# A decoder layer on eight cores: keys, own tokens and gain brought into place by TensorE, and the FFN's first weight slots given out in halves

## The chip, the cores and the metric

One Trainium2 chip, all 8 of its cores. Every core runs the same program on its own inputs, without talking to the others: it computes 64 of the 512 positions of the output. The metric is the device time of the slowest core in microseconds.

## The reference, cut to what matters

One hybrid decoder layer over 512 positions of width 1024, batch 1, in float32:

```
mod = silu(c) @ w_ada + b_ada;  sh_m, sc_m, gt_m, sh_f, sc_f, gt_f = split(mod, 6)
h = rmsnorm(x, g_mix) * (1 + sc_m) + sh_m
qa, ka, va, qb, kc, vc, ksl, vsl, kwn, vwn, gl = split(h @ w_in)
o_a = moba_attention(qa, ka, va)                  # 8 heads, block-selected keys
k_cmp, v_cmp = compress(kc, ...), compress(vc, ...)   # 32-position windows, stride 16, MLP
o_b = nsa_attention(qb, k_cmp, v_cmp, ksl, vsl, kwn, vwn, sigmoid(gl))   # 8 heads, 2 KV groups
x = x + gt_m * (concat(o_a, o_b) @ w_out)
h = rmsnorm(x, g_ffn) * (1 + sc_f) + sh_f
gate, up = split(h @ w_gu)                        # 2 x 2816 columns
x = x + gt_f * ((silu(gate) * up) @ w_down)
```

All softmaxes but the compressed branch's add a relative-position bias; queries and keys are normalised per head.

## The kernel before, in words

Everything is one function, `layer` (line 77). Each of the five engines has an instruction stream written out by hand in its own block, and semaphores order them: SP (line 319) issues nearly all weight loads, GpSimd or POOL (399) the `ada_l` weights and small moves, ScalarE or ACT (454), VectorE or DVE (679), TensorE or PE (979). A stream is worked strictly in order, so an instruction that waits holds up everything behind it on its engine, and a DMA issue that waits holds up the queue of its engine.

**Stages.** Each core holds all 512 tokens of x transposed in `xs`, rolled so that its own 64 tokens stand last (`OWN`).

1. *Start.* Sums of squares, the row scale `rsb` (L1016 is its matmul, L483 its evacuation), and the modulation of the first norm: `rows(e)` (L990) multiplies silu(c) with tile `ada_e[e]`, `columns(e)` (L997) turns the result. `prepare(kk)` scales x, and h is kept as a sum of two reduced-precision parts, `hhi` (ScalarE, L490) and `hlo` (VectorE, L719), as the weights are: `w_high(w)` (L479) and `w_low(w)` (L726) split each weight row `wraw` into `whi` and `wlo`.
2. *Three phases of key and value projections*, 8 weight rows each (w = 0 to 23), three passes per product (L1029, L1050); `s_pw` counts the rows TensorE is done with. Phase 1 gives `kc` and `vc`, transposed, in banks 0 and 1, and the MoBA keys; phase 2 the other NSA keys and values, with `queries(kk)` (L1040), `gates()` and the key transposes `turn_keys` (L1090) between its rows; phase 3 the MoBA values, with the compression MLP `hidden(j)` (L1171) and `compressed()` between them.
3. *The later modulations.* 32 tiles `ada_l` of 512 KB are loaded by GpSimd (`late(h)`, L422) into four half slots of `ring_a`, for h = 4 to 7 into other places. VectorE adds them up in `acc_l` (L741, L744; `s_lc` counts them), and `reduce_late(v, bank)` (L1139) sums over partitions into a bank, which `mod_late` (L754, L757) writes to its place. L757 multiplies `1 + sc_f` by `gff`, the gain g_ffn repeated over 64 partitions, loaded by ACT's queue at L493.
4. *Compression input.* ScalarE copies banks 0 and 1 to `kcE` at L506 with even and odd positions apart. Four DMAs on POOL's queue (L434) bring `kcE` from (group g on partitions 64g, parity r) to `Kst` with parity on the partition halves. GpSimd adds the position embedding (L445), which gives `R`, the stationary operand of `hidden`; `R` is first used in phase 3. Before R, GpSimd issues `near_in(0)` and `late(8)` to `late(10)`; `late(11)` and on stand behind it.
5. *Attention*, 12 tiles of logits over three engines (`scores`, `logits`, `expo`, `turn`, `pt_evac`), with `late(22)` to `late(27)` between them, then the output projection `project`, and x1 = gate times projection plus the core's own tokens `xof`, which ACT's queue loads at L634 within the attention.
6. *FFN*: 24 gate/up tiles and 11 down-projection tiles, up to 1 MB each, matmuls at L1294 and L1314.

**The order around the change.** SP issues in the order written at lines 319 to 397: pairs of a `main` tile (`ada_e`, `wq`, `w1`, `wo`; four slots, each freed by `s_used`) and one or two key/value rows (`keyval`, freed by `s_wlo`), then the 35 FFN tiles by `ffn(f)`. Their places are given out by `order_f`: z0 to z3, c0, c1, m0 to m2, n0 to n2, w0 to w3 (the slots of `main`), a0, a1 (`ring_a`), then the same again as TensorE frees them. The first use of a kind waits: z for `s_pw` = 24 (ringz lies on the memory of `hhi` and `hlo`: z0 on rows 0 to 3 of `hhi`, z1 on rows 4 to 7, z2 and z3 likewise on `hlo`), c for `s_kc` (compression done), m for `s_pvA`, n for `s_pvB` (the two attention groups done), w for `s_used`, a for `s_lc`. The gates in the code before:

```
order_f = [(k, i) for k, n in (("z", 4), ("c", 2), ("m", 3), ("n", 3), ("w", 4), ("a", 2)) for i in range(n)]
...
                elif i == 0:
                    sp.wait_ge(*dict(z=(s_pw, N_KV), c=(s_kc, 1), m=(s_pvA, 1), n=(s_pvB, 1))[kind])
```

`xof` lies on the memory of `buf4` before the change and on that of `gff` after it.

Of the kernel before, what the change touches and what calls it, by code (L numbers as in the profile page):

```python
# [76 lines left out]
def layer(nc, xT, xo, cols, shc, oneh, rel, off, gain, ada_e, ada_l, wkv1, wkv2, wq, w1, wo, gu0, gu1, dn,  # L77
# [5 lines left out]
    with ExitStack() as top:  # L83
# [29 lines left out]
        gff = sb("gff", [P, HALF])  # L113
# [18 lines left out]
        xof = sb("xof", [P, HALF])  # L132
# [71 lines left out]
        s_par, s_shc, s_rel, s_gl, s_w2, s_xo, s_off, s_gff, s_bvd, s_kstin = map(  # L204
            sem, "par_in shc_in rel_in gl_in w2_in xo_in offs_in gff_in bias_dram kcv_moved".split())
# [8 lines left out]
            sem, "eps_set pool_init silc_done pre_done gv_done bv_psum bv_sbuf xsq xsq_added xss_psum xstd xrec xrs_psum xrs"  # L214
# [185 lines left out]
        def _(pool):  # L400
# [54 lines left out]
        def _(act):  # L455
# [224 lines left out]
        def _(dve):  # L680
# [749 lines left out]
```

## Time and profile before

| | us |
|---|---|
| median of 2 runs | 269.71 (268.91 to 270.51) |
| the profiled execution's own time | 269.23 |
| its span, slowest core (core 1) | 267.4 |
| spans of the 8 cores | 264.2 to 267.4 |
| granted TensorE clock, mean by core | 0.971 to 0.986 |

The span runs from the first to the last instruction of a core; 1.8 us of the execution's time lie around it. Times inside the profile count from the span's start. PE is TensorE's matmuls, PEld its weight loads, DVE VectorE, ACT ScalarE, POOL GpSimd, SP SyncE, and a q behind a name means the engine's sequencer, which issues DMAs. The page's slices are 40 equal parts of the span, each digit the busy share in tenths. Of the DMA queues q1 is SP's, q10 ACT's and q0 POOL's; all share 16 DMA engines. "us to landing" is the time from issue to the last byte.

### The profile page before, as it was taken

How to read it: one execution, taken by the hardware profiler on the slowest of the kernel's cores; microseconds unless marked ns; L12 is line 12 of the kernel's file. 1: busy time of each engine (PE TensorE's matmuls, PEld its weight loads, DVE VectorE, ACT ScalarE, POOL GpSimd, SP SyncE). 2: the span in 40 equal slices, each digit the busy share in tenths (PEclk: the TensorE clock that was granted, in tenths of full speed). 3: DMA queues.
4: the chain of work that ended last, by engine and by line, in shares of the span. 5: the costliest groups of instructions: out<-in, count | busy, mean ns of one | idle time of the engine just before them, and what ended most of it. 6: DMA issues, size and time to landing. Idle time of an engine off the chain costs nothing.

```text
span 267.4 us, 3327 instructions; the slowest of 8 cores (264.2 to 267.4 us)
## 1 busy us (share of the span) xinstructions
PE 228.5 (85%) x1280; PEld 134.8 (50%) x1280; DVE 121.1 (45%) x223; ACT 88.3 (33%) x174; POOL 32.0 (12%) x57
## 2 busy tenths in 40 slices
PE   2268999999999999899997994994899999687574
PEld 0056777667854588566784652441333334344342
DVE  0535677767551968536936979704701000100002
ACT  4523223322741086639427555341200000000000
POOL 6004000000518104000210101100000000000000
PEclk9999999999999999999999999998699999979999
DMA  6999999999999999999999999999999999999961
GB/s 165 301 342 338 310 348 330 348 303 332 328 269 343 332 324 348 324 337 349 314 314 297 337 331 338 341 347 349 344 341 336 349 326 319 341 327 353 352 207 44
DMA packets 18512, 84.73 MB, mean 317 GB/s; under 512 B 2443, under 2 KB 3116, under 8 KB 12608
## 3 DMA queue, kind: packets, MB, share of 16 engines
q1 hardware_dynamic: 12552, 65.42, 74.1%
q0 software_dynamic: 5120, 18.17, 20.5%
q10 hardware_dynamic: 824, 0.92, 1.2%
q8 instruction: 10, 0.16, 0.3%
q14 instruction: 6, 0.05, 0.1%
HBM read 83.64 MB, written 0.33 MB: 314 GB/s over the span
## 4 chain that ended last, share of the span: by engine, by line
PE 44%; DMA 39%; DVE 10%; ACT 3%; issue 3%; SPq 1%; DVEq 0%
PE ps L1294 14%; DMA main<-dn_dram 12%; DMA wraw<-wkv_dram 9%; PE ps L1029 9%; DMA main<-ada_e_dram 9%; DMA ring_a<-ada_l_dram 5%; DMA xs<-xT_dram 4%; PE ps L1040 3%; PE ps L1050 3%; PE ps L1224 3%; PE ps L990 2%; DVE acc_l L744 2%; PE ps L1101 1%; PE ps L1128 1%; DVE L L888 1%
## 5 line engine op out<-in xcount | busy, mean ns | idle before, releaser
L1029 PE MATMUL ps<-whi,hhi 128*128 128x512 f32 x96 | 40.2, 419 | 1.2 <-ACT VB L581 1.2
L1029 PE MATMUL ps<-wlo,hhi 128*128 128x512 f32 x96 | 37.7, 392 | 0.0
L1029 PE MATMUL ps<-whi,hlo 128*128 128x512 f32 x96 | 37.6, 391 | 0.0
L744 DVE SCALAR_TENSOR_TENSOR acc_l<-ring_a,silc,acc_l 128x1024 f32<-128x1024 f32 x24 | 30.7, 1281 | 7.8 <-DMA ring_a<-ada_l_dram 7.2
L479 ACT ACTIVATE whi<-wraw 128x512 fp32r<-128x512 f32 (+1 forms) x20 | 14.3, 713 | 35.8 <-DMA wraw<-wkv_dram 23.2
L1029 PEld LDWEIGHTS ps<-whi,hhi 128*128 128x128 f32 x96 | 18.1, 189 | 12.0 <-issue 6.1
L422 POOL DMA_DIRECT2D ring_a<-ada_l_dram x28 | 15.2, 548 | 73.8 <-DVE acc_l L744 48.8
L726 DVE TENSOR_TENSOR wlo<-wraw,whi 128x512 fp32r<-128x512 f32 (+1 forms) x20 | 15.9, 794 | 10.8 <-ACT whi L479 10.7
L1029 PEld LDWEIGHTS ps<-whi,hlo 128*128 128x128 f32 x96 | 18.1, 188 | 4.2
L1029 PEld LDWEIGHTS ps<-wlo,hhi 128*128 128x128 f32 x96 | 18.2, 190 | 3.1
L968 DVE TENSOR_TENSOR actn<-ps,sil 128x512 f32<-128x512 f32 (+1 forms) x3 | 1.9, 646 | 37.6 <-ACT sil L672 37.6
L1294 PE MATMUL ps<-ringz,xof 128*64 128x512 f32 (+1 forms) x64 | 14.5, 606 | 0.7 <-ACT xof L665 0.7
L975 DVE TENSOR_TENSOR h<-ps,mod 128x256 f32<-128x256 f32 x2 | 0.8, 420 | 30.5 <-PE ps L1314 30.5
L624 ACT ACTIVATE PT<-ps 128x512 f32<-128x512 f32 x12 | 7.1, 597 | 15.0 <-PE ps L1110 15.0
L672 ACT ACTIVATE sil<-ps 128x512 f32<-128x512 f32 (+1 forms) x3 | 1.7, 562 | 29.6 <-PE ps L1294 29.6
L990 PE MATMUL ps<-main,silc 128*32 128x256 f32 x128 | 10.3, 447 | 1.4 <-DMA main<-ada_e_dram 0.9
L1110 PEld LDWEIGHTS ps<-shp,L 128*128 128x128 f32 x48 | 5.3, 141 | 11.4 <-DVE L L904 7.2
L1110 PE MATMUL ps<-shp,L 128*128 128x128 f32 x48 | 7.4, 281 | 4.2 <-DVE L L904 3.4
L1314 PE MATMUL ps<-main,actT 128*64 128x256 f32 x64 | 7.8, 385 | 3.6 <-DMA main<-dn_dram 3.6
L1314 PE MATMUL ps<-ringm,actT 128*64 128x256 f32 x48 | 7.4, 465 | 3.3 <-DMA ringm<-dn_dram 3.3
L490 ACT ACTIVATE hhi<-buf,sh 128x512 fp32r<-128x512 f32 x8 | 5.8, 725 | 11.3 <-DVE buf L716 11.3
L1294 PEld LDWEIGHTS ps<-ringz,xof 128*64 128x64 f32 x64 | 4.8, 153 | 9.2 <-issue 8.1
(185 smaller groups left out, 368.3 us busy)
## 6 DMA issues: line engine op xcount, KB each, us to landing
ring_a<-ada_l_dram POOLq DMA_DIRECT2D x28, 512.0 KB, 12.5
main<-ada_e_dram SPq DMA_DIRECT2D x8, 1024.0 KB, 22.4
main<-wq_dram SPq DMA_DIRECT2D x4, 1024.0 KB, 23.3
main<-w_dram SPq DMA_DIRECT2D x4, 1024.0 KB, 21.0
main<-wo_dram SPq DMA_DIRECT2D x4, 1024.0 KB, 15.1
ringz<-gu_dram SPq DMA_DIRECT2D x4, 1024.0 KB, 16.7
main<-gu_dram SPq DMA_DIRECT2D x4, 1024.0 KB, 24.0
main<-dn_dram SPq DMA_DIRECT2D x4, 1024.0 KB, 33.1
```

The lines of the kernel that those rows point to most:

```text
L422: pool.dma_start(late_slot(h), ada_l[h]).then_inc(late_sem(h)[0], 16)
L479: nc.scalar.activation(split(0, w), raw_slot(w), ACT.Copy).then_inc(s_whi, 1)
L726: TT(split(1, w), raw_slot(w), split(0, w).bitcast(F32), ALU.subtract).then_inc(s_wlo, 1)
L744: ins = STT(acc_l[:, :], w_, s_, acc_l[:, :], ALU.mult, ALU.add)
L990: mm = MM(MISC[q:q + 32, 256:512], view(silc[:, k:k + 1], [[0, 32]]), main[:, main_slot(e), 256 * k:256 * k + 256], start=(k < 4), stop=(k ...
L1029: mm = MM(bank[:, :], H[h][:, kk, P * t:P * t + P], split(p, w)[:, c0:c0 + 512], start=(kk == 0 and i == 0), stop=(kk == KD - 1 and i == 2))
L1040: mm = MM(Q_BANK[64 * a:64 * a + 64, :], ho[:, kk, :], main[:, main_slot(I_Q + j), c:c + HALF], start=(kk == 0), stop=(kk == KD - 1))
L1050: mm = MM(ps[b][:, :], split(w, kk)[:, P * b:P * b + P], H[h][:, kk, :], start=(kk == 0 and i == 0), stop=(kk == KD - 1 and i == 2))
L1110: mm = nc.tensor.transpose(T_BANK[t % 2][:, P * j:P * j + P], L[:, t % 4, P * j:P * j + P], ident)
L1224: mm = MM(O_BANK[64 * a:64 * a + 64, :], mixT[:, kk, :], main[:, main_slot(j), c:c + HALF], start=(kk == 0), stop=(kk == KD - 1))
L1294: mm = MM(ps[1 + 2 * (s % 2) + b][64 * a:64 * a + 64, 0:w], h2T[:, kk, :], f_slot(f)[:, c:c + w], start=(kk == 0), stop=(kk == KD - 1))
L1314: mm = MM(Y_BANK[b][64 * a:64 * a + 64, 0:256], actT[:, i, :], f_slot(f)[:, c:c + 256], start=(i == 0), stop=(i == N_HID - 1))
```

## The change

- The four moves `Kst`<-`kcE` go. ScalarE writes the half of each bank that is on its right partitions straight into `Kst` and the other half into a smaller `kcE`; TensorE swaps the partition halves of `kcE` through bank 5 (`exchange_keys`, after row 9 of phase 2), ScalarE evacuates it, and GpSimd copies the few wrapped-around columns and builds R, now behind `late(11)`.
- The load of `xof` goes. TensorE transposes the core's own columns of `xs` into bank 6 behind `rows(1)`, ScalarE evacuates them behind the first `hhi` row.
- The gain comes as two rows of 2 KB; TensorE spreads them over the partitions in bank 3 within `reduce_late(V_SCF)`, VectorE copies that out and then multiplies by it, and `scores(1)` waits for the copy.
- The places z0 and z2 are given out first, at `s_pw` = 20, then c0, c1, then z1 and z3 at `s_pw` = 24.
- SP issues rows 8 and 9 ahead of `wq` tile 0; the second bias row, `next_offset(1)`, then comes right behind that tile.

The diff, cut to its core:

```diff
-        order_f = [(k, i) for k, n in (("z", 4), ("c", 2), ("m", 3), ("n", 3), ("w", 4), ("a", 2)) for i in range(n)]
+        order_f = [("z", 0), ("z", 2), ("c", 0), ("c", 1), ("z", 1), ("z", 3)]
+        order_f += [(k, i) for k, n in (("m", 3), ("n", 3), ("w", 4), ("a", 2)) for i in range(n)]
...
+            keyval(KD)
+            keyval(KD + 1)
             for j in range(4):
                 mainw(I_Q + j)
                 if j == 0:
                     next_offset(1)
-                keyval(KD + 2 * j)
-                keyval(KD + 2 * j + 1)
+                else:
+                    keyval(KD + 2 * j)
+                    keyval(KD + 2 * j + 1)
...
+                elif kind == "z":
+                    sp.wait_ge(s_pw, N_KV if i % 2 else 2 * KD + 4)
                 elif i == 0:
-                    sp.wait_ge(*dict(z=(s_pw, N_KV), c=(s_kc, 1), m=(s_pvA, 1), n=(s_pvB, 1))[kind])
+                    sp.wait_ge(*dict(c=(s_kc, 1), m=(s_pvA, 1), n=(s_pvB, 1))[kind])
...
-            pool.wait_ge(s_ev1, 2)
-            for g in range(2):
-                for r in range(2):
-                    pool.dma_start(Kst[64 * r:64 * r + 64, g, :, :], kcE[64 * g:64 * g + 64, r, :, :]
-                                   ).then_inc(s_kstin, 16)
             pool.wait_ge(s_bvd, 64)
             near_in(0)
-            for h in range(8, 11):
+            for h in range(8, 12):
                 late(h)
-            pool.wait_ge(s_kstin, 64)
+            pool.wait_ge(s_ev1, 3)
+            nc.gpsimd.tensor_copy(Kst[:, :, :, SEQ // 2:KW], Kst[:, :, :, 0:KW - SEQ // 2]).then_inc(s_R, 1)
+            pool.wait_ge(s_R, 1)
...
-            act.dma_start(gff[:, :], gain).then_inc(s_gff, 16)
+            act.wait_ge(s_mcol, KD)
+            for a in range(2):
+                act.dma_start(grow[64 * a:64 * a + 1, :], gain[a:a + 1, :]).then_inc(s_gff, 16)
...
+                if kk == 0:
+                    act.wait_ge(s_bvp, 2)
+                    nc.scalar.activation(xof[:, :], ADA[:, :], ACT.Copy)
...
-                for at, n in ((0, SEQ // 2), (SEQ // 2, KW - SEQ // 2)):
-                    i = nc.scalar.activation(kcE[:, :, b, at:at + n],
-                                             ps[b][:, 0:2 * n].rearrange("p (m r) -> p r m", r=2), ACT.Copy)
+                for g in range(2):
+                    h = slice(64 * g, 64 * g + 64)
+                    e = ps[b][h, :].rearrange("p (m r) -> p r m", r=2)
+                    nc.scalar.activation(Kst[h, g, b, 0:SEQ // 2], e[:, g, :], ACT.Copy)
+                    i = nc.scalar.activation(kcE[h, b, :], e[:, 1 - g, :], ACT.Copy)
...
+            act.wait_ge(s_glp, 2)
+            for g in range(2):
+                h = slice(64 - 64 * g, 128 - 64 * g)
+                i = nc.scalar.activation(Kst[h, g, :, 0:SEQ // 2],
+                                         KEX_BANK[h, :].rearrange("p (b m) -> p b m", b=2), ACT.Copy)
+            i.then_inc(s_ev1, 1)
             w_high(KD + 5)
...
-            act.dma_start(xof[:, :], xo).then_inc(s_xo, 16)
...
-                    dve.wait_ge(s_gff, 16)
-                    STT(modl(v), bank[:, :], 1.0, gff[:, :], ALU.add, ALU.mult).then_inc(s_modl, 1)
+                    nc.vector.tensor_copy(modl(v), GAIN_BANK[:, :]).then_inc(s_modl, 1)
+                    dve.wait_ge(s_modl, 2)
+                    STT(modl(v), bank[:, :], 1.0, modl(v), ALU.add, ALU.mult).then_inc(s_modl, 1)
...
             rows(1)
+            for kk in range(KD // 2):
+                for a in range(2):
+                    k = kk + KD // 2 * a
+                    mm = MM(ADA[64 * a:64 * a + 64, P * kk:P * kk + P], xs[:, k, OWN], ident, start=True, stop=True)
+            mm.then_inc(s_bvp, 1)
...
+                if v == V_SCF:
+                    pe.wait_ge(s_gff, 32)
+                    pe.wait_ge(s_ev2, 4)
+                    for a in range(2):
+                        r = 64 * a
+                        mm = MM(GAIN_BANK[r:r + 64, :], ones[r:r + 1, 0:64], grow[r:r + 1, :], start=True, stop=True)
                 mm.then_inc(s_red, 1)
+
+            def exchange_keys():
+                pe.wait_ge(s_ev1, 2)
+                pe.wait_ge(s_ksq, 4)
+                for g in range(2):
+                    o = 64 * g
+                    mm = MM(KEX_BANK[o:o + 64, :], ident[:, 64 - o:128 - o], kcE[:, :, :].rearrange("p b m -> p (b m)"),
+                            start=True, stop=True)
+                mm.then_inc(s_glp, 1)
...
-                        pe.wait_ge(*((s_ksq, 4), (s_qev, 1), (s_ev2, 1), (s_ev2, 2))[t])
+                        pe.wait_ge(*((s_ev1, 3), (s_qev, 1), (s_ev2, 1), (s_ev2, 2))[t])
```

## Rows read from the trace of the kernel before

**Rows 1.** The page, parts 1 to 3: busy time, slices, DMA queues.

```profile
...
PE 228.5 (85%) x1280; PEld 134.8 (50%) x1280; DVE 121.1 (45%) x223; ACT 88.3 (33%) x174; POOL 32.0 (12%) x57
...
PE   2268999999999999899997994994899999687574
...
DMA  6999999999999999999999999999999999999961
...
DMA packets 18512, 84.73 MB, mean 317 GB/s; under 512 B 2443, under 2 KB 3116, under 8 KB 12608
...
q0 software_dynamic: 5120, 18.17, 20.5%
q10 hardware_dynamic: 824, 0.92, 1.2%
...
```

**Rows 2.** The chain of waits, its end; start us, us, what.

```profile
...
227.30 32.36 DMA main<-dn_dram
...
259.70 3.27 PE ps L1314 x28
...
```

**Rows 3.** Busy time by stretches; last PEclk, DMA share, GB/s.

```profile
...
75.00:80.00 5.00, 5.00 (x52) 3.26 (x49) 3.29 (x6) 1.62 (x4) 0.00 (x0) 1.00 1.05 258
130.00:140.00 10.00, 10.00 (x57) 8.15 (x56) 5.94 (x12) 3.52 (x6) 1.14 (x4) 1.00 0.98 309
140.00:150.00 10.00, 8.32 (x44) 5.38 (x43) 7.35 (x20) 7.22 (x14) 1.50 (x3) 1.00 0.99 310
230.00:250.00 20.00, 14.27 (x105) 7.43 (x101) 1.15 (x2) 0.98 (x2) 0.00 (x0) 0.91 0.99 346
...
```

**Rows 4.** DMA issues of the whole span; median us to landing last.

```profile
...
Kst<-kcE POOLq DMA_DIRECT2D x4, 132.0 KB, 8.0
gff<-gain_dram ACTq DMA_DIRECT2D x1, 256.0 KB, 9.2
xof<-xo_dram ACTq DMA_DIRECT2D x1, 256.0 KB, 11.2
...
```

**Rows 5.** Groups of instructions; count, busy us, mean ns, idle before.

```profile
...
L1139 PE MATMUL ps<-acc_l,ones 128*64 128x512 f32 x16 | 4.2, 602 | 0.0
...
L1016 PE MATMUL ps<-shp,xst 128*128 128x128 f32 x8 | 2.1, 441 | 0.0
...
L506 ACT ACTIVATE kcE<-ps 128x512 f32<-128x512 f32 (+1 forms) x4 | 1.3, 389 | 0.0
...
L757 DVE SCALAR_TENSOR_TENSOR rsb<-ps,gff 128x512 f32<-128x512 f32 x1 | 0.7, 683 | 0.0
...
```

**Rows 6.** Timeline of TensorE, two places.

```profile
...
24.52 0.77 PE L1050 MATMUL ps<-hhi,whi 128*128 128x512 f32 x1 [0.39 <-DVE hlo L719]
...
80.77 1.94 PE L1040 MATMUL ps<-main,ho 128*64 128x512 f32 x8
...
```

**Rows 7.** Timeline of GpSimd, the R adds.

```profile
...
81.46 5.31 POOL L445 TENSOR_TENSOR R<-Kst,par 128x512 f32<-128x512 f32 x4 [7.14 <-DMA Kst<-kcE]
```

**Rows 8.** Timeline of VectorE, two accumulations.

```profile
...
85.97 1.88 DVE L741 SCALAR_TENSOR_TENSOR acc_l<-ring_a,silc,offs 128x1024 f32<-128x1024 f32 x1 [7.09 <-DMA ring_a<-ada_l_dram]
...
142.31 1.28 DVE L744 SCALAR_TENSOR_TENSOR acc_l<-ring_a,silc,acc_l 128x1024 f32<-128x1024 f32 x1 [2.20 <-DMA ring_a<-ada_l_dram]
...
```

**Rows 9.** Timeline of the SP queue.

```profile
...
128.11 0.33 SPq L338 DMA_DIRECT2D main<-wo_dram  x1
140.57 2.09 SPq L389 DMA_DIRECT2D ringz<-gu_dram  x4
...
158.21 2.31 SPq L389 DMA_DIRECT2D ringm<-gu_dram  x3
178.22 1.86 SPq L389 DMA_DIRECT2D ringn<-gu_dram  x3
```

**Rows 10.** Tile main, window 127.9 to 130: the last wo load.

```profile
...
DMA to landing us min/median/max: 13.9/13.9/13.9
```

**Rows 11.** Tile ringm, window 158 to 161: its three gu loads.

```profile
...
DMA to landing us min/median/max: 20.4/24.4/27.1
```

More of the change, by code:

```diff
@@ L74, in view, with layer @@
     return bass.AP(ap.tensor, ap.offset + off, [list(ap.ap[0])] + dims)
-def layer(nc, xT, xo, cols, shc, oneh, rel, off, gain, ada_e, ada_l, wkv1, wkv2, wq, w1, wo, gu0, gu1, dn,
+def layer(nc, xT, cols, shc, oneh, rel, off, gain, ada_e, ada_l, wkv1, wkv2, wq, w1, wo, gu0, gu1, dn,
           wgl, w2, out):
@@ L112, in layer @@
         mod0 = sb("mod0", [P, HALF])
-        gff = sb("gff", [P, HALF])
+        xof = sb("xof", [P, HALF])
         rsb = sb("rsb", [P, SEQ])
@@ L130, in layer @@
             wlo = sb("wlo", [P, 2, PH_W[0]], F32R, c)
-        xof = sb("xof", [P, HALF])
+        sb("spare", [P, HALF])
         h2T = xof[:, :].rearrange("p (k t) -> p k t", t=TOK)
@@ L167, in layer @@
         with ExitStack() as c:
-            kcE = sb("kcE", [P, 2, 2, KW], F32, c)
+            kcE = sb("kcE", [P, 2, SEQ // 2], F32, c)
+            sb("kcE_spare", [P, 4 * KW - SEQ], F32, c)
             Kst = sb("Kst", [P, 2, 2, KW], F32, c)
@@ L193, in layer @@
         mrow = mixT[:, 0:4, :].rearrange("p k t -> p (k t)")
+        grow = mixT[:, :, :].rearrange("p k t -> p (k t)")
         sel = shp[:, S_SEL:S_SEL + 1]
@@ L202, in layer @@
         late_sem = lambda h: (s_al[h], 16) if h < 8 else (s_al[h % 4], 16 * ((h - 8) // 4 + 2))
-        s_par, s_shc, s_rel, s_gl, s_w2, s_xo, s_off, s_gff, s_bvd, s_kstin = map(
-            sem, "par_in shc_in rel_in gl_in w2_in xo_in offs_in gff_in bias_dram kcv_moved".split())
+        s_par, s_shc, s_rel, s_gl, s_w2, s_off, s_gff, s_bvd = map(
+            sem, "par_in shc_in rel_in gl_in w2_in offs_in gff_in bias_dram".split())
         s_x = [sem(f"x{i}_in") for i in range(4)]
@@ L213, in layer @@
         s_eps, s_init, s_silc, s_pre, s_gvd, s_bvp, s_bvs, s_sq, s_sqd, s_ssp, s_xstd, s_xrec, s_rsp, s_rsb = map(
[L214 removed]
+            sem, "eps_set pool_init silc_done pre_done gv_done bv_x_psum bv_sbuf xsq xsq_added xss_psum xstd xrec xrs_psum xrs"
             .split())
@@ L219, in layer @@
         s_qev, s_qss, s_qst, s_qr, s_qn, s_glp, s_gle, s_sig, s_qtp, s_qbd = map(
-            sem, "q_evac q_ss q_std q_rec q_normed gates_psum gates_evac gates_done qT_psum q_blocks".split())
+            sem, "q_evac q_ss q_std q_rec q_normed gates_keys_psum gates_evac gates_done qT_psum q_blocks".split())
         s_ksq, s_kss, s_kstd, s_kr, s_kn, s_kT, s_kTe = map(
@@ L254, in layer @@
         Q_BANK, ADA, MISC = ps[4], ps[6], ps[7]
-        S_BANK = [ps[2], ps[3]]
+        S_BANK, GAIN_BANK = [ps[2], ps[3]], ps[3]
         T_BANK = [ps[5], ps[4]]
         NSA_BANK, MOBA_BANK = ps[0], ps[1]
-        O_BANK = MOBA_BANK
+        O_BANK, KEX_BANK = MOBA_BANK, ps[5]
         Y_BANK = [ps[0], ps[3]]
@@ L445, in _ @@
                     nc.gpsimd.tensor_tensor(R[:, kv, :, g, :], win, pe_, ALU.add).then_inc(s_R, 1)
-            for h in range(11, 14):
+            for h in range(12, 14):
                 late(h)
@@ L953, in _ @@
             dve.wait_ge(s_x1r, 1)
-            dve.wait_ge(s_modl, 3)
+            dve.wait_ge(s_modl, 4)
             for c in range(2):
@@ L970, in _ @@
             mod_late(V_GTF, MISC)
-            dve.wait_ge(s_modl, 4)
+            dve.wait_ge(s_modl, 5)
             for c in range(2):
@@ L1098, in scores @@
                     pe.wait_ge(s_ev2, 3 + t)
+                    if t == 1:
+                        pe.wait_ge(s_modl, 3)
                 else:
@@ L1136, in reduce_late @@
                 if v:
-                    pe.wait_ge(s_modl, v)
+                    pe.wait_ge(s_modl, v + (v > V_SCF))
                 for a in range(2):
@@ L1157, in _ @@
                     reduce_late(V_GTM, ADA)
+                elif kk == 1:
+                    exchange_keys()
                 elif kk == 7:
@@ L1164, in hidden @@
                 if j == 0:
-                    pe.wait_ge(s_R, 4)
+                    pe.wait_ge(s_R, 5)
                     pe.wait_ge(s_qbd, 2)
@@ L1404 @@
     off = np.stack([b[g] for g in later])
-    gain = folded(np.repeat(a["g_ffn"], TOK, 0))
+    gain = a["g_ffn"].reshape(2, HALF)
     shared = {k: np.ascontiguousarray(v) for k, v in dict(
@@ L1411 @@
     for core in range(NCORES):
-        own = slice(TOK * core, TOK * core + TOK)
         shc, valid = shape_constants(core)
@@ L1420 @@
             xT=np.ascontiguousarray(np.roll(xrows, -TOK * (core + 1), 2).reshape(P, 4, 2, SEQ).transpose(1, 0, 2, 3)),
-            xo=np.ascontiguousarray(folded(x[own])), cols=mine, shc=shc, **shared).items()})
+            cols=mine, shc=shc, **shared).items()})
     nc = _bacc.Bacc("TRN2", target_bir_lowering=False, num_devices=1)
```

2 lines of the change are left out of this document (removed).

## The prediction, made before the changed kernel was run

> **What bounds the kernel now.** I read the page's activity lines first, then its queue table, the end of the chain of waits, and last single stretches. The DMA line stands at 9 (90% or more) in 37 of 40 slices and falls off only in the first and in the last two; TensorE's line has nines from its fifth slice on, with breaks from the twenty-second [rows 1]. 84.73 MB pass in 267.4 us, 317 GB/s with both ends included. The chain of waits ends the same way: the last down-projection tile of `main` is issued at 227.30, lands at 259.66, and TensorE then has 3.27 us of work before the last vector steps [rows 2]. So the end is set by a transfer that stood in a full queue, and the time is bytes over rate, as long as the queue never runs empty. TensorE is the second limit: it is nearly full from 24.5 to about 142 us [rows 1, 6]. It doesn't set the end because of what comes behind: 11 down-projection tiles. A tile is 8 matmuls, each recorded as two instructions; TensorE needs 3.27 us for 28 of them, so 1.87 us per tile [rows 2], and the queue delivers one of 1.05 MB in 1.05 / 0.346 = 3.03 us [rows 3]. That gives back 11 x 1.16 = 12.8 us of any TensorE delay before the FFN.
>
> **Part 1, transfers that go.** The four moves `Kst`<-`kcE` (132 KB each, 0.541 MB), `gff` and `xof` (256 KB each, 0.524 MB together) leave [rows 4]; two rows of `gain` of 2 KB come in, nothing beside it. Cost in engine time from the queue table [rows 1]: q10 (ACT's) took 1.2% of 267.4 = 3.21 us for 0.92 MB, 3.5 us per MB, so 0.524 x 3.5 = 1.83 us. q0 (POOL's) took 20.5% = 54.8 us for 18.17 MB, 3.02 per MB, so 0.541 x 3.02 = 1.63 us. Sum **3.46 us**. Upper bound: while the `Kst` moves flow (75 to 80 us) the engines are full (1.05) but carry only 258 GB/s [rows 3]; against the mean of 317 that is 59 x 5 = 0.30 MB, 0.9 us more, so 4.4. Lower bound: the moves read SBUF, not HBM; if HBM were what is short, only 0.524 MB would count, 0.524 / 0.317 = 1.65 us. I take 3.46, since the fall to 258 says that the moves hold the engines.
>
> The Trainium skill (DMA: Bandwidth & Descriptors, Where 436 GB/s comes from) says that for HBM to SBUF transfers the HBM side, about 358 GB/s per core, binds, and for SBUF to SBUF ones the fabric. By that rule the `Kst` moves would ride in spare room and the sum would be the lower bound, 1.65. The row of 75 to 80 us speaks against it, the 346 GB/s of 230 to 250 us, close under the page's limit, for it.
>
> **Part 2, what TensorE takes over.** Three insertions, all in its busy stretch. `exchange_keys` and the gain rows are two matmuls of 512 columns each, the form of the reduction at L1139: 16 instructions in 4.2 us over four calls, 1.05 each [rows 5]. The own tokens are 8 matmuls of 128 columns behind `rows(1)`. Nearest row: 8 instructions (4 such matmuls) at L1016 in 2.1 us, so at most 4.2 for eight; lower, by columns from L1139 (0.26 us per instruction of 512 columns, a quarter of it for 128), 16 x 0.065 = 1.05. I take 2.0, between them, since half the array is written here as at L1139, while the short instructions are nearer to L1016. TensorE had 0.39 us of idle there [rows 6], so 1.6 stays. TensorE's lateness before the attention: 1.05 + 1.05 + 1.6 = **3.7 us** (bounds 2.8 and 5.9). On the path to the end it is 0, covered by the 12.8 us of the down-projection; without that cover it is 3.7.
>
> **Part 3, ScalarE, VectorE, GpSimd.** ScalarE's two evacuations of 0.7 us per bank become four half-partition ones (group L506, 1.3 us in all for both banks [rows 5]); I estimate 2.6, plus two for the exchanged half at about 0.6 and one for the own tokens at 0.6. ScalarE is 33% busy [rows 1]; behind them wait `keys_out` and, at the exchange, `w_high(KD + 5)`. Cost 0, at most 1.3, if TensorE waits for the split behind them. VectorE gets one more copy of 512 columns, 0.68 us (the one at L757 took 683 ns [rows 5]), in front of `late(16, 17)` and so in front of the ring slots of two `ada_l` loads: these come up to 0.7 later, under TensorE's own 3.7. GpSimd: `late(11)` no longer stands behind R, which helps; R itself now waits for the exchange. Row 9's queries ended at 80.77 + 1.94 = 82.7 [rows 6], so the exchange ends at 82.7 + 3.7 - 1.05 (the gain comes later) = 85.3, two evacuations 1.2, a short copy 0.3: R runs 86.8 to 92.1 instead of 81.46 to 86.77 [rows 7]. It is needed only in phase 3, six rows later, so R costs nothing itself. But it now lies beside the key norms: at 85.97 VectorE's accumulation took 1.88 us beside the last R add, where the same form takes 1.28 elsewhere [rows 7, 8]. The price is between 0 and all four adds, 5.3 us, for VectorE, and `turn_keys(0)` on TensorE follows the norms closely. I take 1, so the attention starts some 4.7 late.
>
> The Trainium skill (SBUF — State Buffer, SBUF: two separate sides) has the pair of ports that VectorE and GpSimd share as an exclusive lock held for a whole instruction. By it VectorE would pay up to the whole 5.3; the stretched accumulation agrees with it.
>
> **Part 4, the order of the FFN's places.** SP now issues z0 and z2 once row 20 is used, that is right behind the last `wo` at 128.11 instead of 140.57 [rows 9]. c0 and c1 follow when the compression is done, z1 and z3 at the old gate. That last `wo` lands at 128.11 + 13.9 = 142.0 [rows 10], 1.4 us after z0 is issued, so before the change this queue nearly ran dry. With the 3.5 us that fall away ahead of it, it would now, and TensorE's lateness would add to it. The new order covers that hole. Its own gain: 130 to 150 us carry 309 and 310 GB/s at shares near 1 [rows 3]. The full share says that the engines had work, so I take **0**; if it was thin supply, filling them to 346 is worth 36.5 x 20 us = 0.73 MB, 2.1 us, the upper end. Lower end 0: the same bytes only come earlier. Rows 8 and 9 ahead of the first `wq` tile: the queue's order changes, not its load, so I take 0. If TensorE waited for one of the tiles, 0.5 MB would be 0.5 / 0.317 = 1.6 us for it, one way or the other, and it has the cover of part 2.
>
> **The next two gates.** ringm is issued at 158.21, ringn at 178.22 [rows 9], both released by the attention. ringm's last tile lands at 160.0 + 27.1 = 187.1 [rows 11], so 8.9 us of queue lie ahead of ringn. After the change: 8.9 - 3.5 (transfers earlier) - 4.7 (attention late) = 0.7. That is just filled; a transfer needs time to start, so I put **0.3 us** of hole on the bill.
>
> **Sum.** 269.23 us is the profiled execution's own time (span 267.4 and 1.8 around it): 269.23 - 3.46 + 0.3 = 266.1. The two runs of the kernel before have their median 0.5 above that execution; I forecast **266.0**, 1.3% below it. What a measurement of this kernel can tell from no change is about 2%, 5.4 us.
>
> **The rivals.** (a) The HBM side is short: only 1.65 us go and the 0.3 comes, 267.9. For it: the steady 346 late in the kernel; against: the 258 at the moves. (b) The queue was thinner than its share shows: 4.4 + 2.1 = 6.5 saved, 262.7. For it: 309 to 310 against 346; against: shares of 0.98 and 0.99. (c) Slower: TensorE's and VectorE's lateness empties the DMA queue ahead of ringn. Place: between ringm's last landing and ringn's issue. Up to 5.4 us late costs nothing, each us beyond it one us of the end; from 8.9 late the kernel is slower than before. With the upper bounds, 5.9 (TensorE) + 5.3 (R beside VectorE) + 0.7 (the gain copy) = 11.9, it would be 269.2 + 3.0 = 272.2. Against: the attention is partly paced by an `ada_l` tile, for which VectorE waited 2.20 us before 142.31 [rows 8], and that doesn't move with TensorE alone. (d) The change doesn't buy what it says: the transfers it removes ran in room left by the others, and the time stays at 269.2. Against: the shares of 0.98 to 1.05 leave no such room [rows 3].
>
> **How the numbers follow.** Forecast as reckoned (264 to 267.3): 0.58. (a) 0.17. (b) 0.13. (c) 0.06. (d) 0.06. The range reaches from (b)'s near end to (a)'s far one: 263.0 to 268.6. Faster by over 2% (under 264.3): (b) and a little of the forecast's edge, 0.15. Slower by over 2%: the far end of (c), 0.04. Within: 0.81.
>
> **What would show it.** Right: 83.7 MB moved, q10 down to some 0.4 MB, the last tile landing 3 to 3.5 us earlier, no dip to 258 at 75 to 80 us, z0 issued at about 129 to 132, ringn issued at 182 to 184, TensorE's FFN starting at 192 to 194 and still waiting for `dn` tiles. Wrong: the DMA share dipping under 0.9 near 183 to 187 (rival c), mean GB/s risen above 320 (rival b), or the share near 1 with fewer GB/s (rival a).

## The result and the profile after

The changed kernel takes 267.33 us (median of 32 runs) against 268.49 for the kernel before (31 runs in the same session): a ratio of **0.9952, interval 0.9935 to 0.9969**, 1.3 us faster. (Some executions run in a slower state of the chip; the ratio leaves them out, the medians don't.) The forecast, 266.0, was 3.2 us below the execution that it was worked from. It had the side right, but the gain came to less than half of it. 267.33 lies at the far edge of the forecast's own range (264 to 267.3), and in size the gain is that of rival (a), 269.23 - 267.9 = 1.3. The experiments show another mechanism than (a)'s, so that this number fits is luck.

The page of the changed kernel (core 3, the slowest), parts 1 to 3:

```profile
span 264.2 us, 3381 instructions; the slowest of 8 cores (262.3 to 264.2 us)
...
PE   2278978998979999899999997698399999998573
...
DMA  6999999999999999999989999999999999999991
...
DMA packets 18035, 83.66 MB, mean 317 GB/s; under 512 B 2349, under 2 KB 3022, under 8 KB 12132
...
q1 hardware_dynamic: 12552, 65.42, 75.2%
q0 software_dynamic: 4928, 17.63, 19.8%
q10 hardware_dynamic: 540, 0.40, 0.5%
...
```

Bytes and queues are as forecast: 1.07 MB less, q10 (ACT's) down from 0.92 to 0.40 MB. But the DMA line now has an eight in slice 20 (132 to 139 us, counted from 0), where there was a nine [rows 1]. The end of the chain of waits:

```profile
...
223.46 32.81 DMA main<-dn_dram
...
256.32 3.45 PE ps L1364 x28
...
```

The last down-projection tile lands at 256.27 instead of 259.66 [rows 2], and the same 28 instructions follow. Stretches of the same core (last columns: granted clock, DMA share, GB/s):

```profile
...
120.00:130.00 10.00, 10.00 (x57) 6.04 (x57) 5.56 (x9) 3.41 (x4) 0.53 (x1) 1.00 1.00 311
130.00:140.00 10.00, 10.00 (x60) 7.80 (x57) 6.43 (x12) 2.82 (x4) 1.58 (x3) 1.00 0.88 271
140.00:150.00 10.00, 9.43 (x45) 6.36 (x44) 5.84 (x14) 7.62 (x15) 1.06 (x2) 1.00 0.97 322
180.00:185.00 5.00, 4.14 (x22) 1.09 (x18) 0.32 (x1) 0.39 (x2) 0.00 (x0) 1.00 0.90 324
230.00:250.00 20.00, 16.33 (x135) 9.20 (x131) 1.16 (x2) 0.98 (x2) 0.00 (x0) 1.00 1.00 345
...
```

Between 130 and 140 us the share is 0.88 with 271 GB/s, where it was 0.98 with 309 [rows 3]; 180 to 185 us is a second hole. Seven of the eight cores show both; core 7 shows neither (0.98 and 0.99). The means of the eight: 120 to 130 us 1.00 before and 0.97 after, 130 to 140 us 0.99 and 0.89, 180 to 185 us 1.00 and 0.91; only 140 to 150 us improved, 0.95 to 1.00.

**Where the time went.** For each core, the queue shares of the page times the span give the time for which the DMA engines were taken, and the rest of the span is idle. Means of eight cores: before 256.6 taken and 9.1 idle, span 265.7; after 252.5 taken and 10.8 idle, span 263.4. So 4.1 us of engine time went, and 1.7 us came back as idle: 1.3 more between 120 and 140 us, 0.5 more in 180 to 185, 0.5 less in 140 to 150, the rest scattered. (These are one execution each; their spans differ by 2.3 us, more than the 1.3 of the ratio.) SP's queue shows what stands at the holes:

```profile
...
114.64 10.01 SPq L342 DMA_DIRECT2D main<-wo_dram  x3
128.83 0.24 SPq L350 DMA_DIRECT2D offs<-off_dram  x1
131.03 0.33 SPq L342 DMA_DIRECT2D main<-wo_dram  x1
131.41 1.06 SPq L398 DMA_DIRECT2D ringz<-gu_dram  x2
138.36 1.15 SPq L398 DMA_DIRECT2D ringc<-gu_dram  x2
144.15 0.88 SPq L398 DMA_DIRECT2D ringz<-gu_dram  x2
160.52 1.77 SPq L398 DMA_DIRECT2D ringm<-gu_dram  x3
180.53 1.33 SPq L398 DMA_DIRECT2D ringn<-gu_dram  x3
...
```

`wo` tile 2, issued at 124.33 as the third of the first row, took (the tile's view, 124 to 125 us):

```profile
...
DMA to landing us min/median/max: 7.5/7.5/7.5
```

It lands at 131.8. `wo` tile 3 and z0 are issued at 131.03 and 131.41, when that queue has almost nothing left. Before, the time from issue to landing of a `wo` tile was 13.9 [rows 10], now it is 7.5: that number is the depth of the queue. Behind the two issues the share falls to about a half before it is full again:

```profile
...
132.00:133.00 1.00, 1.00 (x6) 0.84 (x5) 1.00 (x2) 0.00 (x0) 0.00 (x0) 1.00 0.51 160
133.00:134.00 1.00, 1.00 (x8) 0.79 (x7) 0.87 (x1) 0.00 (x0) 0.00 (x0) 1.00 0.61 184
134.00:135.00 1.00, 1.00 (x7) 0.82 (x6) 0.30 (x1) 0.95 (x2) 0.53 (x1) 1.00 1.01 360
...
181.00:182.00 1.00, 1.00 (x6) 0.43 (x8) 0.00 (x0) 0.00 (x0) 0.00 (x0) 1.00 0.74 274
...
```

The last row is from the second hole. At the second gate the last of ringm (issued at 161.64) lands after:

```profile
...
DMA to landing us min/median/max: 12.4/16.5/21.1
```

at 182.7, 2.2 us behind the issue of ringn at 180.53, against 8.9 before [rows 9, 11]. 2.2 us of queue were too few there: the row of 181 to 182 us has a share of 0.74. At the first gate the share was full again 3 us after the issue. What TensorE, ScalarE and GpSimd took over (groups: count, busy us, mean ns):

```profile
...
L452 POOL TENSOR_TENSOR R<-Kst,par 128x512 f32<-128x512 f32 x4 | 7.0, 1779 | 0.1
...
L522 ACT ACTIVATE Kst<-ps 64x256 f32<-64x256 f32 x4 | 1.5, 380 | 0.1
L523 ACT ACTIVATE kcE<-ps 64x256 f32<-64x256 f32 x4 | 1.5, 368 | 0.0
...
L1046 PE MATMUL ps<-shp,xs 128*64 128x128 f32 x16 | 1.1, 279 | 0.0
...
L1178 PE MATMUL ps<-mixT,ones 1*64 1x512 f32 x4 | 1.1, 613 | 0.0
...
L1187 PE MATMUL ps<-kcE,shp 128*64 128x512 f32 x4 | 1.0, 592 | 0.0
...
```

And TensorE has one wait in phase 2 that the kernel before has on no core:

```profile
...
75.85 1.94 PE L1068 MATMUL ps<-main,ho 128*64 128x512 f32 x8 [1.36 <-ACT VA L513]
...
```

1.36 us ahead of the first queries, released by ScalarE's key evacuations (L513), which stand behind the longer `Kst` and `kcE` ones. ringn is issued 2.3 us later than before, on the slowest cores and as a mean of the eight.

### The profile page after: what moved, and what is told of

It is laid out like the page before. It is cut to its first block, busy times and chain, and to the rows that moved or that the text cites. A ratio compares the mean times of both kernels' runs of the same rounds, so it can differ in the third digit from the quotient of the medians.

```text
span 264.0 us, 3381 instructions; the slowest of 8 cores (262.3 to 264.2 us)
## 1 busy us (share of the span) xinstructions
PE 227.2 (86%) x1304; PEld 134.6 (51%) x1304; DVE 125.8 (48%) x224; ACT 90.9 (34%) x181; POOL 32.5 (12%) x54
## 2 busy tenths in 40 slices
DMA packets 18035, 83.66 MB, mean 317 GB/s; under 512 B 2349, under 2 KB 3022, under 8 KB 12132
## 4 chain that ended last, share of the span: by engine, by line
PE 58%; DMA 26%; DVE 7%; ACT 5%; issue 2%; SPq 1%; DVEq 0%
PE ps L1057 20%; DMA main<-ada_e_dram 14%; DMA main<-dn_dram 12%; PE ps L1344 12%; PE ps L1068 3%; PE ps L1221 3%; PE ps L1274 3%; PE ps L1078 2%; PE ps L1012 2%; PE ps L1132 1%; PE ps L1159 1%; PE ps L1170 1%; DVE acc_l L765 1%; PE ps L1364 1%; PE ps L1141 1%
## 5 line engine op out<-in xcount | busy, mean ns | idle before, releaser
L765 DVE SCALAR_TENSOR_TENSOR acc_l<-ring_a,silc,acc_l 128x1024 f32<-128x1024 f32 x24 | 32.7, 1364 | 0.6
L747 DVE TENSOR_TENSOR wlo<-wraw,whi 128x512 fp32r<-128x512 f32 (+1 forms) x20 | 17.0, 852 | 13.2 <-ACT whi L486 13.2
L1068 PE MATMUL ps<-main,ho 128*64 128x512 f32 x32 | 7.7, 604 | 1.3 <-ACT VA L513 1.3
```

The lines of the kernel that those rows point to most:

```text
L747: TT(split(1, w), raw_slot(w), split(0, w).bitcast(F32), ALU.subtract).then_inc(s_wlo, 1)
L765: ins = STT(acc_l[:, :], w_, s_, acc_l[:, :], ALU.mult, ALU.add)
L1068: mm = MM(Q_BANK[64 * a:64 * a + 64, :], ho[:, kk, :], main[:, main_slot(I_Q + j), c:c + HALF], start=(kk == 0), stop=(kk == KD - 1))
```

## The experiments

Three theories stood against each other. **F**, the forecast's: the transfers' 3.46 us leave the end one for one, and TensorE's lateness is covered. **G**: the savings put the transfers ahead of what releases them, SP's gates follow TensorE, and the queue runs empty there. **H**, the forecast's rival (a): HBM is short, only 1.65 us go. The experiments ran on three chips: e5, e6, e8 and e9 on one on which the kernel before takes 268.7 us, e1 to e4 on a second and e7 and e10 to e12 on a third, on both of which it takes 272.5. Each ratio is to the kernel before on its own chip, and 0.1% is 0.27 us. The changed kernel itself ran on none of the three in these groups, so a comparison with its 0.9952 takes for granted that this ratio holds on the other chips, which no run shows. Where two experiments on one chip answer the same question, they are the better evidence.

**e1, the bytes alone.** The kernel before without the removed transfers:

```diff
-                    pool.dma_start(Kst[64 * r:64 * r + 64, g, :, :], kcE[64 * g:64 * g + 64, r, :, :]
-                                   ).then_inc(s_kstin, 16)
+            nc.gpsimd.memset(Kst[:, :, :, :], 0.5).then_inc(s_kstin, 1)
...
-            act.dma_start(gff[:, :], gain).then_inc(s_gff, 16)
...
-            act.dma_start(xof[:, :], xo).then_inc(s_xo, 16)
...
+            nc.gpsimd.memset(gff[:, :], 1.0).then_inc(s_gff, 1)
```

> The kernel before without the four Kst moves and without the gff and xof loads; nothing is added to TensorE, and the order of the FFN places is the old one. Left out of the computation: R is built from a constant, the gain is 1, and the residual adds the gate in place of the own tokens. Theory F (the forecast's sum): the 3.46 us of transfers leave the end one for one, about 265.0 us against 268.5, ratio 0.987. Theory G (the gates): the transfers run ahead by 3.5 us, but SP has nothing to issue between the last wo (about 127.5) and the old z gate (about 140.6), so the DMA share falls to 0.85 or less between 135 and 142 us and 1.5 to 2.5 us are lost again there: 266.5 to 267.5, ratio 0.993 to 0.996. Theory H (HBM is what is short): only 1.65 us, ratio 0.994, with DMA shares of 1 everywhere.

Measured: ratio **1.0252** (1.0205 to 1.0299), 6.9 us slower; all three missed. VectorE and GpSimd of its slowest core:

```profile
...
77.47 6.43 DVE L722 TENSOR_TENSOR wlo<-KTb,whi 128x512 fp32r<-128x512 f32 x1 [2.42 <-ACT whi L477]
...
85.68 0.69 DVE L722 TENSOR_TENSOR wlo<-wraw,whi 128x512 fp32r<-128x512 f32 x1 [1.18 <-ACT whi L477]
...
```

```profile
...
78.16 5.17 POOL L443 TENSOR_TENSOR R<-Kst,par 128x512 f32<-128x512 f32 x4
...
```

Without the wait for the moves, R is built at once, and one of VectorE's splits beside it takes 6.43 us instead of 0.69 (6.40 to 6.43 on the eight cores). TensorE waits 6.05 us for what stands behind it. Its first product with R comes at 120.1 us, where it comes at 111.2 in e4, which moves all the bytes on this same chip, and the engines are idle for 18.0 us instead of e4's 10.3 (means of the cores). So a late TensorE does show at the end: the 12.8 us of cover in the forecast don't hold. In the changed kernel R again lies beside VectorE's work, the key norms, but those have room:

```profile
...
86.26 4.83 DVE L798 TENSOR_TENSOR buf<-buf,kstat 128x512 f32<-128x512 f32 x4
...
```

4.83 us instead of 2.5 for the four norms, between 2.51 (core 2) and 7.11 (core 7) over the cores. TensorE has no wait behind them that the kernel before doesn't have as well.

**e8, the same with R held back** to about its old time:

```diff
             pool.wait_ge(s_kstin, 1)
+            pool.wait_ge(s_modl, 1)
```

> e1 again, with R held back until VectorE has finished its modulation copy (about 79 us), as it was by the Kst moves in the kernel before, so that the four R adds of GpSimd fall into VectorE's idle stretch. In e1 they began at 78.16 beside a VectorE split, which took 6.43 us instead of 0.69, and TensorE's attention came 8 us late. Left out as in e1: keys, gain and own tokens are constants or stand-ins. If the late TensorE was all that made e1 slow, the time falls below before. Theory F: the full 3.46 us, ratio 0.987. Theory G: the queue runs empty between the last wo and the z gate, 1.5 to 2.5 us of it are lost, ratio 0.993 to 0.996, with a DMA share of 0.85 or less in 130 to 150 us. Theory H: 1.65 us, ratio 0.994, with shares of 1.

Measured: **0.9959** (0.9943 to 0.9975), G's range (H's figure lies at its edge). The row of 140 to 150 us:

```profile
...
140.00:150.00 10.00, 9.36 (x50) 6.52 (x49) 7.23 (x20) 8.30 (x16) 1.06 (x2) 1.00 0.70 221
...
```

0.84 as a mean of the cores, and 253.0 us taken instead of 256.6. The engine time is saved (3.6 us), and 1.9 of it come back as idle (11.1 against 9.1), though TensorE has not one instruction more. As means of the cores the last `wo` lands at 138.5 us, where it landed at 141.2 before, and the z gate opens at 140.9: that is G's hole. e5, below, moves all the bytes on this same chip and has 256.4 us taken, which makes the saving 3.4 us, twice H's 1.65. On the other two chips the saving is less clear. On the second, e1 and e3 without the bytes have 256.4 and 256.8 taken, e4 and e2 with them 258.7 and 259.6, so 1.9 to 3.3 us. On the third, e10 and e11 move 0.52 MB more than e7 and e12 and have the same mean, 256.2, where the forecast's price is 1.83. Two runs that move the same bytes there (e7 and e12) differ by 1.2.

**e2, the bytes put back** into the changed kernel as dummies (the reads and landing places differ, sizes and queues don't, but for 4 KB per `Kst` move):

```diff
+            for g in range(2):
+                for r in range(2):
+                    pool.dma_start(rall[64 * r:64 * r + 64, SEQ * g:SEQ * g + SEQ],
+                                   kcE[64 * g:64 * g + 64, :, :].rearrange("p b m -> p (b m)")).then_inc(s_k2, 16)
...
+            act.dma_start(kcx[:, 0:HALF], xT[0][:, 0, :]).then_inc(s_g2, 16)
...
+            act.dma_start(spare[:, :], xT[0][:, 1, :]).then_inc(s_x2, 16)
```

> The changed kernel with its transfers put back as dummies on the same queues and at the same places (4 x 128 KB SBUF to SBUF on POOL, 2 x 256 KB on ACT), R waiting for the first four. Against the changed kernel (0.9952 of before). Theory F: 3.4 us more, ratio to before 1.008. Theory G: the dummies fill the holes of 120 to 140 and 180 to 185 us, in which all 8 cores had a DMA share of 0.97, 0.89 and 0.91, so only some 1.5 to 2.2 us more, ratio 1.001 to 1.004, and the share in 130 to 140 is back above 0.95. Theory H: 1.7 us more, ratio 1.0015, and the share in 130 to 140 stays at 0.89.

Measured: **1.0019** (0.9992 to 1.0045). F's 1.008 is out; G and H are not told apart by the time. The share of 130 to 140 us is 0.95 as a mean of the cores, where the changed kernel had 0.89; that is close to what G says and not what H says:

```profile
...
130.00:140.00 10.00, 10.00 (x54) 7.41 (x52) 7.24 (x11) 2.82 (x4) 1.58 (x3) 1.00 0.97 307
...
```

But e3, on the same chip and without the dummies, has 0.94 there as well, so the dummies are not shown to have filled the hole. R also waits for them, and TensorE's first product with R comes 1.5 us later than in e3 (115.3 and 113.8, means of the cores).

**e3 and e4, the order of the FFN places**: the changed kernel with the old order, and the kernel before with the new one.

```diff
-        order_f = [("z", 0), ("z", 2), ("c", 0), ("c", 1), ("z", 1), ("z", 3)]
-        order_f += [(k, i) for k, n in (("m", 3), ("n", 3), ("w", 4), ("a", 2)) for i in range(n)]
+        order_f = [(k, i) for k, n in (("z", 4), ("c", 2), ("m", 3), ("n", 3), ("w", 4), ("a", 2)) for i in range(n)]
...
-                elif kind == "z":
-
-                    sp.wait_ge(s_pw, N_KV if i % 2 else 2 * KD + 4)
```

> The changed kernel with the old order and gate of the FFN places (z0 to z3 at row 24, then c). Theory F: the same bytes, no change, ratio to before 0.995. Theory G: the last wo lands at about 139.6 and the z gate is at about 143, so the queue stands empty for 3 us more: ratio 1.004 to 1.008, slower than the changed kernel by 2.5 to 3.5 us, with a DMA share near 0.6 to 0.7 in 138 to 144.

Measured: **1.0015** (0.9992 to 1.0038), slower than the changed kernel by some 1.7 us, less than G's 2.5 to 3.5 but not F's nothing. The hole is there and shallower than reckoned, 0.80 as a mean:

```profile
...
140.00:150.00 10.00, 9.42 (x42) 6.42 (x42) 5.87 (x13) 6.94 (x13) 1.06 (x2) 1.00 0.86 258
...
```

> The kernel before with only the new order and gates of the FFN places. Theory F: 0, ratio 1.000. Theory G: before, the share of 140 to 150 us was 0.95 as a mean of 8 cores (0.5 us of idle); that hole is filled, so 0.3 to 0.6 us less, ratio 0.998.

Measured: **0.9992** (0.9968 to 1.0015): not told from either theory by the time; the share of 140 to 150 us is 0.995 instead of 0.945. So by itself the new order is worth anything from 0.9 us gained to 0.4 lost, and beside the removed transfers some 1.7, if the changed kernel's ratio holds on this chip.

**e5 and e6, 3.6 us more of TensorE work** in each of the two kernels:

```diff
-                for a in range(2):
+                for a in [0, 1] * (5 if v == V_GTM else 1):
                     mm = MM(bank[64 * a:64 * a + 64, :], ones[:, 0:64], acc_l[:, HALF * a:HALF * a + HALF],
```

> The kernel before with 3.6 us more of TensorE work in phase 2 (the first reduction's two matmuls four times more, 0.9 us each); same result, same transfers. Theory F: covered by the down-projection and by 8.9 us of queue ahead of ringn: 0, ratio 1.000. Theory G: the z gate comes 3.6 us later, the last wo lands no later than by 1 to 2, so 1.5 to 2.5 us of empty queue: ratio 1.006 to 1.009, with a DMA share in 140 to 150 of about 0.8 against 0.95.

Measured: **1.0087** (1.0068 to 1.0106), 2.3 us, G's.

```profile
...
140.00:150.00 10.00, 9.43 (x44) 6.62 (x43) 5.88 (x15) 6.45 (x12) 1.05 (x2) 1.00 0.69 227
...
```

> The changed kernel with the same 3.6 us of TensorE work. Theory F: 8.9 - 3.5 - 2.4 (measured lateness) - 3.6 leaves no queue ahead of ringn, 0.6 to 1.5 us: ratio to before 0.998 to 1.001. Theory G: the queue already runs empty in 120 to 140 and at 180, so the added work counts one for one, 2.5 to 3.6 us more: ratio 1.004 to 1.009.

Measured: **1.0091** (1.0069 to 1.0112), 3.7 us more than the changed kernel, at G's upper end. Both kernels, 1.07 MB apart, now take the same time, and this comparison is on one chip. In 95 to 100 and 130 to 140 us:

```profile
...
95.00:100.00 5.00, 5.00 (x24) 2.86 (x23) 4.09 (x2) 0.00 (x0) 4.16 (x4) 1.00 0.64 231
...
130.00:140.00 10.00, 10.00 (x53) 7.08 (x50) 6.64 (x9) 2.81 (x5) 1.58 (x3) 1.00 0.81 253
...
```

In e5, 1.8 us of the added 3.6 are new idle (10.9 against 9.1), in e6 2.9 (13.7 against 10.8), means of the cores. Only 0.8 of e6's 2.9 stand between 120 and 140 us, and at 180 to 185 the hole is smaller than in the changed kernel. The greater part, 2.3 us, stands between 90 and 120 us, where the changed kernel had none and where SP waits for TensorE before the last `w1` tiles and the first `wo`. So G's amount is about right, and its place is only in part: with TensorE this late, earlier gates run thin too. ringn is issued 2.5 us later in e5 than in the kernel before and 3.3 later in e6 than in the changed one (means of the cores), less than the 3.6 put in.

**e9 and e7, finer gates** in the changed kernel. e9 has both parts, e7 only the second:

```diff
+                if j == 3:
+                    ffn(0)
+                    ffn(1)
                 mainw(I_O + j)
...
+        order_f += [("m", 0), ("m", 1), ("m", 2), ("n", 1), ("n", 2), ("w", 0), ("w", 1), ("n", 0), ("w", 2), ("w", 3),
+                    ("a", 0), ("a", 1)]
...
+                elif kind == "n":
+                    sp.wait_ge(*((s_pvB, 1), (s_L, 12), (s_S, 12))[i])
```

> The changed kernel with its gates made finer, nothing else: z0 and z2 are issued ahead of the last wo (at about 129.2 instead of 131.4), and of the later places n1 waits for the last logits, n2 for the last scores, w0 and w1 for the first half of the projection, all ahead of n0. Theory G: the holes at 130 to 140 (share 0.89) and 180 to 185 (0.91) close in part, 0.5 to 1.3 us less than the changed kernel: ratio to before 0.990 to 0.993. Theory F and H: no change from 0.995.

Measured: **0.9927** (0.9910 to 0.9944), faster than both kernels. SP's queue (core 0) and the stretch of 130 to 140 us:

```profile
...
128.75 0.81 SPq L396 DMA_DIRECT2D ringz<-gu_dram  x2
130.63 0.33 SPq L343 DMA_DIRECT2D main<-wo_dram  x1
...
174.65 0.88 SPq L396 DMA_DIRECT2D ringn<-gu_dram  x2
...
```

```profile
...
130.00:140.00 10.00, 10.00 (x58) 7.86 (x55) 6.41 (x11) 2.82 (x4) 1.58 (x3) 1.00 1.01 306
...
```

z0 and z2 go out at 128.75 and two of ringn's places at 174.65, seven us ahead of the third, which has the old gate (181.66). The shares, as means of the cores, are 0.98 in 130 to 140 us and 1.00 in 180 to 185; idle falls from 10.8 to 9.6 us, at 253.1 taken.

> The changed kernel with only the n and w places of e9 made finer, z0 and z2 as in the change. Theory G: it closes the hole of 180 to 185 us (0.45 us of idle) and leaves that of 130 to 140: 0.3 to 0.6 us less than the changed kernel, ratio 0.993 to 0.9945. If e9's gain came from the early z places alone: 0.995.

Measured: **0.9894** (0.9857 to 0.9932), at or below the expected range and not separable from e9. The share of 180 to 185 us is 0.99, that of 130 to 140 stays at 0.92. That fits the gates of n and w as what pays, but doesn't show it: on this chip e10 (1.00) and e12 (0.99), with the change's own gates, have hardly a hole in 180 to 185 to close. Whether the early z places add anything stays open too.

**e10 and e11, gain and own tokens by transfer again**, only the keys by TensorE, with the change's gates (e10) and e9's (e11):

```diff
-            act.wait_ge(s_mcol, KD)
-            for a in range(2):
-                act.dma_start(grow[64 * a:64 * a + 1, :], gain[a:a + 1, :]).then_inc(s_gff, 16)
+            act.dma_start(gff, gain).then_inc(s_gff, 16)
...
+            act.dma_start(xof[:, :], xo).then_inc(s_xo, 16)
...
-                    mm = MM(ADA[64 * a:64 * a + 64, P * kk:P * kk + P], xs[:, k, OWN], ident, start=True, stop=True)
...
-                        mm = MM(GAIN_BANK[r:r + 64, :], ones[r:r + 1, 0:64], grow[r:r + 1, :], start=True, stop=True)
```

> The changed kernel with gain and own tokens loaded again as before (two loads of 256 KB on ACT's queue), and their TensorE work (2.0 and 1.0 us) gone; only the keys go by TensorE, order and gates stay new. Theory F: 1.83 us more transfers, ratio to before 1.002. Theory G: TensorE's time counts about one for one (e5, e6) and the loads fall in part into holes, so -1.5 to -2.2 for TensorE and +0.5 to +1.0 for the loads: ratio 0.990 to 0.9935, faster than the changed kernel.

Measured: **0.9939** (0.9912 to 0.9966). F's 1.002 is out. It is not told from the changed kernel's 0.9952, so this part of the change bought nothing that these runs can see: 0.5 MB against 1.1 us of TensorE for the gain and 1.1 to 2.0 for the own tokens. The shares of 120 to 150 us are 0.99 to 1.00 on average.

> e10 with the finer gates of e9. Theory G: with the holes closed the loads' bytes count again, but TensorE is no longer late: between 1.0 us faster than e9 and 0.3 slower, ratio to before 0.989 to 0.994. Theory F: 1.83 us slower than e9, ratio 0.9995.

Measured: **0.9925** (0.9897 to 0.9953), in G's range, as good as e9. Against e10, its neighbour on one chip without the finer gates, it measured 0.4 us faster, which the intervals don't tell from nothing; e10 had no hole left for the gates to close.

**e12, rows 8 and 9 behind the first `wq` tile again**:

```diff
-            keyval(KD)
-            keyval(KD + 1)
             for j in range(4):
                 mainw(I_Q + j)
                 if j == 0:
                     next_offset(1)
-                else:
-                    keyval(KD + 2 * j)
-                    keyval(KD + 2 * j + 1)
+                keyval(KD + 2 * j)
+                keyval(KD + 2 * j + 1)
```

> The changed kernel with rows 8 and 9 issued behind the first wq tile again. Both theories: same bytes, the queue is full there: no difference from the changed kernel, ratio 0.995, within 0.3 us.

Measured: **0.9998** (0.9977 to 1.0020): against 0.995, so my expectation was wrong. By the two ratios the reorder carries 1.2 us (0.5 to 2.0), nearly all of the change's gain. The other runs of this chip agree: TensorE's first queries start at 79.2 us here and at 76.7 in e7 and in e10 (means of the cores), and e12 has 1.2 us more idle than they. TensorE at the first product of row 8, core 0:

```profile
...
75.64 0.77 PE L1054 MATMUL ps<-whi,hhi 128*128 128x512 f32 x1 [2.12 <-ACT kcE L520]
...
```

2.12 us of waiting that the changed kernel doesn't have. The profile names ScalarE's evacuation as what ended it; row 8's split stands ahead of that on ScalarE and had waited 5.6 us until its tile landed at 73.6, where it landed at 67.0 in the changed kernel and 66.2 in the one before. Of the 7.4 us against the kernel before, 1.7 are a later issue and 5.7 a longer way from issue to landing (28.5 against 22.8). What lengthened it is argued, not shown by a run of its own: two bias moves and three `ada_l` tiles, which POOL used to issue at 71.6 to 74.3 behind the wait for the keys' evacuation, and a fourth tile, which used to go behind R at 86.7, go out at 55.7 to 58.9 in the changed kernel and at 58.1 to 61.3 here, and would take the engines ahead of that row. On core 2 the same wait is 0.3 us, on core 7 1.5, on core 5 there is none.

## Why the prediction missed in size

- **Part 1, the transfers (3.46 us): the size holds on one chip.** The DMA engines were taken 4.1 us less in the change and 3.4 less on the chip of e8, but 1.9 to 3.3 on the second, and on the third the part for gain and own tokens doesn't show. That these bytes hold the engines is shown, by the 4.1 and 3.4 us and by the stretch of 75 to 80 us (mean of the cores: 274 GB/s with the moves, 344 without, at shares of 1.03 and 0.99), so rival (a) is out as the cause in those runs. The Trainium skill (DMA: Bandwidth & Descriptors, Where 436 GB/s comes from) gives 358 GB/s per core as what binds HBM transfers. By that alone the SBUF moves would not have counted; this case's engine time says that they did.
- **"As long as the queue never runs empty", the step that failed.** The hole was put down at 0.3 us, at ringn alone, from "8.9 - 3.5 - 4.7 = 0.7, just filled". It measured 1.7 us, 1.9 in e8, and most of it stands between 120 and 140 us, where part 4 said that the new order covers it. It covers only what lies behind the last `wo`: SP works in order, z0 stands behind that tile, and that tile behind `next_offset(3)` (128.83) and TensorE's `hidden` (131.03). I had compared one landing, 142.0, with one gate, 140.57, and not the depth ahead of each `wo` issue. I had also read one core: core 1 has a share of 0.99 in 140 to 150 us, the mean of the eight is 0.95 and core 6 has 0.78, so that some cores had this hole before the change. And at ringn 2.2 us of queue were left, more than I reckoned, and the share fell all the same.
- **Cover of TensorE: wrong.** I had 12.8 us of room from the down-projection. It is real for TensorE, but TensorE also releases the transfers. e5 costs 2.3 us for 3.6, e6 3.7 for 3.6. By that, rival (c)'s mechanism is what took back the gain, at another place and from the first microsecond on instead of from 5.4.
- **TensorE's added work**: 3.7 us reckoned; exchange 1.0, gain 1.1, own tokens 1.1 on four cores and 2.0 on the other four, as taken. ringn came 2.3 late, not 4.7: R beside VectorE cost TensorE nothing, and the early stretch gave some back. What I put at 0, ScalarE's longer evacuations, cost TensorE 1.3 to 1.5 us on all eight cores, at and just over its own bound of 1.3.
- **Rows 8 and 9**, put at 0 "or 1.6 one way or the other": e12 says about 1.2. What fits is that a POOL wait that I saw go ("`late(11)` no longer stands behind R, which helps") also set the time of three other loads and two moves.
- **Part 3's port price**: 0 to 5.3, taken 1. The Trainium skill (SBUF — State Buffer, SBUF: two separate sides) calls the shared ports a lock that whichever of the two engines starts first holds for a whole instruction. The trace agrees that one blocks the other, but not in who and how long: in e1 the VectorE split is recorded as starting 0.69 us ahead of the first add and still lost all four adds' time, 6.43 against 0.69 us.
- **The signs.** As foreseen: 83.66 MB, 0.40 MB on q10, the last tile 3.4 us earlier, 338 GB/s at 75 to 80 us, z0 at 131.4. Not: ringn at 180.5 instead of 182 to 184, TensorE's FFN from 191.0 instead of 192 to 194, and rival (c)'s sign, a dip near 183 to 187, came at 180 to 182 (row 181 to 182 us: 0.74).
- **Slips.** 266.0 is 1.2% below 269.23 and 1.4% below 269.71, not 1.3%. The measurement told a difference of 0.5% from none, not only 2%.

What stays open: the ratio says 1.3 us where the two profiled executions say 2.3 of mean span; why holes of 1.7 and 1.9 us pass so nearly one for one to the end, but e9's closing of 1.2 us of them gave only 0.7; and how much of each comparison with the changed kernel is the difference between chips.

## What to carry to other kernels

Where the DMA engines are full, the time is engine time plus idle time: reckon both, and read the depth of the queue (issue to landing) at every gate, not only at the last one. A saving in bytes moves the transfers ahead of the compute that frees their places, and part of it is lost at the thinnest gate. A finer or earlier gate adds no work to any engine; in e9 it closed both holes (0.7 us against the changed kernel, intervals overlapping), while moving the gain and the own tokens to TensorE bought nothing measurable. Test a change and its variants on one chip, since the holes differ between chips. When a wait is taken out of an in-order queue, list every transfer behind it, since all of them move.

## What the runs showed of the hardware

- A VectorE instruction with two SBUF inputs, recorded as starting 0.69 us before four GpSimd adds in a row, took 6.43 us instead of 0.69 (e1, and 6.40 to 6.43 on all eight cores). In the changed kernel four key norms beside the same adds took 2.51 to 7.11 us over the cores instead of 2.5, while the adds took 7.0 instead of 5.3 (core 3).
- Moves from SBUF to SBUF hold the DMA engines like loads from HBM: the stretch of 75 to 80 us carries 274 GB/s with them and 344 without, at shares of 1.03 and 0.99 (means of the cores, before and after).
- A queue with 2.2 us of work left showed a DMA share of 0.90 over the next 5 us (core 3). After the last `wo` and z0 were issued at 131.0 and 131.4 us, the share was 0.51 and 0.61 in the rows of 132 and 133 us and 1.01 from 134 on.
